# A larger first fill of expert weights, eight experts at fixed positions, and a step of four at the end of a mixture-of-experts layer

## The edit

The first four gate and up loads shift by two places in the ring. The gate tiles of experts 0 and 1 now go to two places outside it: one over the buffers of the expert outputs (`yhi`, `ylo`), one over `xn`, both idle until the first pair has its products. The two ring places that this frees take the gate tiles of experts 4 and 5. Experts 4 to 7 get fixed positions too, so their loads need no sorted order, and they form a second group of two PAIR steps. The last group is now two steps of QUAD; the four down tiles of its last step are loaded as halves of 512 columns, first all right halves, then all left ones, and their products, the combine and the final arithmetic follow half by half. The turning of the slots moves from before the first gate_up to behind it, and the last quarter of the first gather is no longer waited for in full. To make room, the routing buffers move over `rsb`.

```diff
@@ -41,13 +41,14 @@
 ROWS = 40
 CAP = 64
 SMALL = 32
-N_FIXED, N_BIG = 4, 40
+N_FIXED, N_BIG = 8, 40
 PAIR, QUAD = 2, 4
 ROUNDS = 1 + (NST * P - SMALL + CAP - 1) // CAP
 EW = KD * FE
 SLOT = 3 * EW
 NSLOT = 4
 NTILE = 3 * NSLOT
+EARLY = 2
 CT = 4
 MR = P // CT * (CT - 1) + NST
 MW = D // CT
...
@@ -141,6 +142,28 @@
         gb = sb("gb", [P, NST, D])
 
 
+        over_rsb = ExitStack()
+        sc = sb("sc", [P, NST, NE], where=over_rsb)
...
-        count_col = sb("count_col", [NE, 1], where=sorting)
-        rank_col = sb("rank_col", [NE, 1], where=sorting)
-        over = sb("over", [1, NE], where=sorting)
-        sorting.close()
+        over_y = ExitStack()
+        slots_turned = sb("slots_turned", [NE, 4, P], where=over_y)
+        over_y.close()
+        over_y = ExitStack()
+        early_tile = [sb("early_tile0", [P, EW], where=over_y), xn]
+        over_y.close()
         yhi = sb("yhi", [P, 2, 512], F32R, where=late)
         ylo = sb("ylo", [P, 2, 512], F32R, where=late)
         chosen = sb("chosen", [P, NST, NE], F32R, where=late)
...
@@ -443,6 +449,22 @@
         def load_of(kind, par, n_load):
             return n_load + par if kind == QUAD else n_load
 
+        def slot_of(i):
+            return (i - EARLY) % NTILE
+
+        def weights_of(kind, par, part, j, opening):
+
+            i = tile_of(kind, par, part, j)
+            return early_tile[i][:, 0:EW] if opening and i < EARLY else tile(slot_of(i))
+
+        def weights_ready(pe, kind, par, part, j, n_load, opening):
+
+            i, load = tile_of(kind, par, part, j), load_of(kind, par, n_load)
+            if opening and i < EARLY:
+                pe.wait_ge(early_loaded[i], 16)
+            else:
+                pe.wait_ge(tile_loaded[slot_of(i)], load * 16 + (16 if i >= EARLY else 0))
+
         block = ctx.enter_context(nc.Block())
 
 
...
+            def load_early(i):
+                sp.dma_start(early_tile[i][:, 0:EW], gate_dram[i]).then_inc(early_loaded[i], 16)
 
             for i in range(N_LOADS - 4, N_LOADS):
                 chunk_free(i)
-            load_tile(0, 0, 0)
-            load_tile(1, 0, 1)
-            load_tile(2, 1, 0)
-            load_tile(3, 1, 1)
+            for part in (1, 2):
+                for j in range(2):
+                    load_tile(tile_of(PAIR, 0, part, j), part, j)
 
             product(sp, "nd1_2")
             sp.dma_start(ws[:, 0:EW].rearrange("p (k f) -> p k f", k=KD),
@@ -493,16 +517,20 @@
             sp.dma_start(ws[:, EW:2 * EW].rearrange("p (k f) -> p k f", k=KD),
                          t["ws_up"][0].rearrange("(k p) f -> p k f", k=KD)).then_inc(ws_loaded, 16)
             sp.wait_ge(wout_half_used, 1)
-            load_tile(4, 2, 0)
-            load_tile(5, 2, 1)
-            for j in range(2):
-                load_tile(tile_of(PAIR, 1, 1, j), 1, 2 + j)
-            product(sp, "y1_1")
             for part in (0, 2):
                 for j in range(2):
                     load_tile(tile_of(PAIR, 1, part, j), part, 2 + j)
+            sp.wait_ge(hm_ready, 2)
+            sp.wait_ge(state_out, 16 * 6)
+            load_early(0)
+            product(sp, "y1_1")
+            for j in range(2):
+                load_tile(tile_of(PAIR, 1, 1, j), 1, 2 + j)
+            product(sp, "x2T3")
+            load_early(1)
+            for j in range(2):
+                load_tile(tile_of(PAIR, 0, 0, j), 0, 4 + j)
             sp.wait_ge(x1_ready, 4)
-            sp.wait_ge(state_out, 16 * 6)
             sp.dma_start(ws[:, 2 * EW:3 * EW], t["ws_down"][0].rearrange("(p j) n -> p (j n)", j=JF)).then_inc(ws_loaded, 16)
 
             def expert_at(position):
-                for two in range(NTILE // 2):
+            def load_columns(i, e, h):
+
+                w = slice(512 * h, 512 * h + 512)
+                ins = sp.dma_start(tile(slot_of(i)).rearrange("p (j n) -> p j n", j=JF)[:, :, w],
+                                   down_dram[e].rearrange("p (j n) -> p j n", j=JF)[:, :, w])
+                ins.then_inc(last_columns if h == 1 else tile_loaded[slot_of(i)], 16)
+
+            def refill(before, n, kind, position, last=False, fixed=False):
+
+                experts = [position + j if fixed else expert_at(position + j) for j in range(NSLOT)]
+                if last:
+                    for two in range(4):
+                        released(before, n, two)
+                        load_tile(2 * two, two // 2, experts[2 * (two % 2)])
+                        load_tile(2 * two + 1, two // 2, experts[2 * (two % 2) + 1])
+                    released(before, n, 4)
+                    for h in (1, 0):
+                        for j in range(NSLOT):
+                            load_columns(tile_of(QUAD, 1, 2, j), experts[j], h)
+                    return
+                for two in range(EARLY // 2 if fixed else 0, NTILE // 2):
                     released(before, n, two)
                     part, j = (two // 2, 2 * (two % 2)) if kind == QUAD else (two % 3, 2 * (two // 3))
                     load_tile(2 * two, part, experts[j])
                     load_tile(2 * two + 1, part, experts[j + 1])
 
+            refill(PAIR, 0, PAIR, 4, fixed=True)
             sp.wait_ge(order_ready, 1)
             for it in range(TURNS):
-                refill(PAIR, 10 * it, QUAD, 24 * it + 4)
-                refill(QUAD, 10 * it + 2, QUAD, 24 * it + 8)
-                refill(QUAD, 10 * it + 3, PAIR, 24 * it + 12)
+                refill(PAIR, 10 * it + 2, QUAD, 24 * it + 8)
+                refill(QUAD, 10 * it + 4, QUAD, 24 * it + 12)
+                refill(QUAD, 10 * it + 5, PAIR, 24 * it + 16)
                 for i in range(3):
-                    refill(PAIR, 10 * it + 4 + 2 * i, PAIR, 24 * it + 16 + 4 * i)
-            refill(PAIR, STEPS - 6, QUAD, NE - 12)
-            refill(QUAD, STEPS - 4, QUAD, NE - 8)
-            refill(QUAD, STEPS - 3, PAIR, NE - 4)
+                    refill(PAIR, 10 * it + 6 + 2 * i, PAIR, 24 * it + 20 + 4 * i)
+            refill(PAIR, STEPS - 4, QUAD, NE - 8)
+            refill(QUAD, STEPS - 2, QUAD, NE - 4, last=True)
 
             def refill_round(r):
...
@@ -1102,26 +1148,29 @@
                              start=(s == 0), stop=(s == 1))
                 ins.then_inc(t_filled, 1)
 
-            def gate_up(kind, par, n, n_load, group):
+            def gate_up(kind, par, n, n_load, group, opening=False):
 
                 w = P // kind
                 if par == 0:
-                    pe.wait_ge(x_copied, group * 4 + 4)
+                    pe.wait_ge(x_copied, group * 4 + (3 if opening else 4))
                     pe.wait_ge(t_copied, n + 1)
                 for part in range(2):
                     for j in range(kind):
-                        pe.wait_ge(tile_loaded[tile_of(kind, par, part, j)], load_of(kind, par, n_load) * 16 + 16)
+                        weights_ready(pe, kind, par, part, j, n_load, opening)
                     for k in range(KD):
+                        if opening and par == 0 and part == 0 and k == 6:
+                            pe.wait_ge(x_copied, group * 4 + 4)
                         for j in range(kind):
-                            weights = tile(tile_of(kind, par, part, j)).rearrange("p (k f) -> p k f", k=KD)
+                            weights = weights_of(kind, par, part, j, opening).rearrange("p (k f) -> p k f", k=KD)
                             slots = slice(par * P + j * w, par * P + (j + 1) * w)
                             ins = mm(bank[6][j * w:(j + 1) * w, part * FE:(part + 1) * FE], xe[:, k, slots],
                                      weights[:, k, :], start=(k == 0), stop=(k == KD - 1))
                     ins.then_inc((gate_used, e_filled)[part], 1)
 
-            def combine(par, n_pair, first=False, final=False):
-
-                for i, n in enumerate((1, 0)):
+            def combine(par, n_pair, first=False, final=False, halves=(0, 1)):
+
+                for i in halves:
+                    n = 1 - i
                     pe.wait_ge(y_hi, n_pair * 2 + (i + 1))
                     pe.wait_ge(y_lo, n_pair * 2 + (i + 1))
                     for s in range(NST):
@@ -1133,12 +1182,17 @@
                 if not final:
                     ins.then_inc(c_used, 1)
 
-            def down(kind, par, n, n_load, group, last):
+            def down(kind, par, n, n_load, group, last, ends=False):
                 w = P // kind
                 for i, h in enumerate((1, 0)):
+                    if ends and i == 0:
+                        pe.wait_ge(last_columns, 16 * NSLOT)
+                    elif ends:
+                        combine(par, n, final=True, halves=(0,))
+                    if i == (1 if ends else 0):
+                        for j in range(kind):
+                            weights_ready(pe, kind, par, 2, j, n_load, False)
                     if i == 0:
-                        for j in range(kind):
```

(143 more changed lines are left out.)

31 lines of the change are left out of this document (5 added, 26 removed).

## The program it belongs to

```python
scores = sigmoid(t @ router_w)                      # 256 x 64
biased = scores + router_bias
grp_score = sum(top_k(biased by groups of 8, 2))
... best 4 of 8 groups, then the best 8 experts of those
gate = top_w / sum(top_w) * 2.5                     # 8 of 64 columns filled for a token
a = silu(t @ w_gate[e]) * (t @ w_up[e])             # w_gate, w_up: 1024 x 256 for each e
y = sum over e of (a * gate[:, e]) @ w_down[e]      # w_down: 256 x 1024
y += (silu(t @ ws_gate) * (t @ ws_up)) @ ws_down    # shared expert
x = x + g2 * y
```

## Where the time went without the edit

| | |
|---|---|
| median of three runs | 664.58 us |
| profiled execution, its own time and its span | 665.88 us, 664.0 us |
| TensorE busy, mean granted clock | 588.1 us (89%), 0.955 |
| bytes moved, mean rate | 252.56 MB, 380 GB/s |
| rate from 180 to 200 us, and from 300 to 400 us | 172 GB/s, 421 GB/s |
| rate from 644 to 646 us, and from 646 to 648 us | 201 GB/s, 25 GB/s |
| first tile load after the first fill issued | 190.4 us |
| first gate_up of the first step | 186.64 to 193.7 us |
| down product of the first step ends, of the second | 199.4 us, about 216.4 us |
| chain that ended last, by engine | PE 64%, DMA 29%, ACT 2%, DVE 2% |

### One profiled run, no edit

How to read it: one execution, slowest core, us unless ns; L and a number is a source line. 1 busy time by engine, 2 the same in 40 slices (tenths; PEclk the granted TensorE clock), 3 DMA queues, 4 the chain that set the end, 5 groups by cost and what they waited for, 6 DMA issues and landing times.

```text
span 664.0 us, 11048 instructions
## 1 busy us (share of the span) xinstructions
PE 588.1 (89%) x4524; PEld 412.9 (62%) x4524; DVE 211.5 (32%) x472; ACT 166.6 (25%) x298; POOL 29.2 (4%) x76
## 2 busy tenths in 40 slices
PE   0689999999899969899999958799999999857984
PEld 0478777778777546576676725566767667424652
DVE  0296867787622201212122212012121212120113
ACT  3163626663522102121212211021212121110210
POOL 1240210010100000000000000000000000000000
PEclk9979999999699989999999988899999999886998
DMA  8997599979849999999999999999999999999971
GB/s 326 383 329 305 207 365 389 410 290 399 341 185 422 366 422 422 421 420 420 420 421 421 420 422 420 420 420 420 420 421 420 421 420 422 419 421 420 422 329 68
DMA packets 47687, 252.56 MB, mean 380 GB/s; under 512 B 5752, under 2 KB 8960, under 8 KB 22800
## 3 DMA queue, kind: packets, MB, share of 16 engines
q1 hardware_dynamic: 45408, 246.50, 91.5%
q0 software_dynamic: 1840, 4.21, 2.0%
q10 hardware_dynamic: 384, 1.08, 0.4%
HBM read 250.06 MB, written 1.72 MB: 379 GB/s over the span
## 4 chain that ended last, share of the span: by engine, by line
PE 64%; DMA 29%; ACT 2%; DVE 2%; SPq 1%; issue 1%; DVEq 0%; ACTq 0%; POOLq 0%
DMA ring<-in_w_up 22%; PE bank L1118 22%; PE bank L1150 10%; PE bank L1092 6%; PE bank L1129 6%; DMA ring<-in_w_mod 4%; PE bank L779 3%; PE bank L775 3%; PE bank L783 3%; PE bank L720 2%; DMA dec<-max_rows 1%; DMA ring<-in_w_in 1%; PE bank L971 1%; PE bank L973 1%; PE bank L1057 1%; PE bank L972 1%
## 5 line engine op out<-in xcount | busy, mean ns | idle before, releaser
L1118 PE MATMUL bank<-ring,xe 128*64 128x256 f32 (+1 forms) x2048 | 197.2, 405 | 32.9 <-DMA ring<-in_w_up 27.5
L1118 PEld LDWEIGHTS bank<-ring,xe 128*64 128x64 f32 (+1 forms) x2048 | 132.7, 134 | 103.4 <-issue 60.8
L1150 PE MATMUL bank<-ring,actT 128*64 128x512 f32 (+1 forms) x512 | 98.3, 626 | 8.0 <-DMA ring<-in_w_down 4.4
L2053 DVE TENSOR_TENSOR act_e<-bank,sil 128x256 f32<-128x256 f32 x26 | 11.0, 425 | 200.8 <-ACT sil L1505 200.8
L2062 DVE SCALAR_TENSOR_TENSOR ylo<-bank,gslot,yhi 128x512 fp32r<-128x512 f32 x52 | 39.0, 751 | 87.7 <-ACT yhi L1510 87.7
L1510 ACT ACTIVATE yhi<-bank,gslot 128x512 fp32r<-128x512 f32 x52 | 35.7, 687 | 122.0 <-PE bank L1150 122.0
L1505 ACT ACTIVATE sil<-bank 128x256 f32<-128x256 f32 x26 | 10.0, 384 | 216.5 <-PE bank L1118 216.5
L1150 PEld LDWEIGHTS bank<-ring,actT 128*64 128x64 f32 (+1 forms) x512 | 30.5, 131 | 54.2 <-issue 53.2
L1092 PE MATMUL bank<-pone,hhi 128*128 128x256 f32 x204 | 50.9, 288 | 0.0
L1092 PE MATMUL bank<-pone,hlo 128*128 128x256 f32 x204 | 49.9, 283 | 0.0
L1129 PE MATMUL bank<-yhi,ptone 128*128 128x512 f32 x104 | 44.0, 423 | 0.5 <-DVE ylo L2062 0.5
(11 more groups left out here) (331 smaller groups left out, 606.5 us busy)
## 6 DMA issues: line engine op xcount, KB each, us to landing
ring<-in_w_gate SPq DMA_DIRECT2D x64, 1024.0 KB, 18.8
ring<-in_w_up SPq DMA_DIRECT2D x64, 1024.0 KB, 20.0
ring<-in_w_down SPq DMA_DIRECT2D x64, 1024.0 KB, 18.6
ring<-in_w_mod SPq DMA_DIRECT2D x12, 2048.0 KB, 13.1
ring<-in_w_in SPq DMA_DIRECT2D x5, 2048.0 KB, 16.4
ring<-in_w_out SPq DMA_DIRECT2D x2, 2048.0 KB, 17.4
ring<-in_w_in SPq DMA_DIRECT2D x1, 1024.0 KB, 6.8
gb<-g_rows POOLq DMA_DIRECT2D x1, 1024.0 KB, 8.3
```

Source lines behind the costliest of these rows:

```text
L1118: ins = mm(bank[6][j * w:(j + 1) * w, part * FE:(part + 1) * FE], xe[:, k, slots], weights[:, k, :], start=(k == 0), stop=(k == KD - 1))
L1150: ins = mm(bank[4 + h][j * w:(j + 1) * w, :], actT[:, f, j * w:(j + 1) * w], weights[:, f, 512 * h:512 * h + 512], start=(f == 0), stop=(f ...
```

## A guess before measuring

The weight stream at 421 GB/s was taken to hold the kernel from about 192 to 641 us. Sum: 664.6 - 6.6 (end) + 1.0 (later stream end) + 1.0 (columns) = 660.0 us, range 657.3 to 663.4.

## Timing with the edit

Run time stayed within half a per cent, down by 0.36%.

The changed kernel takes 662.02 us, the median of 20 runs (660.78 to 664.45), against 664.63 us for the kernel before in 20 runs of its own (662.98 to 666.22). The ratio is 0.9964, with a 95% interval of 0.9955 to 0.9974: 2.6 us by the medians, 1.7 to 3.0 us by the interval. The direction was forecast, and 660.0 us was the forecast time.

What follows compares the result with a forecast made beforehand.

Steps and rivals of the forecast that it cites:

- Point 1: Front: two tiles more ahead fill 5.0 us, but the first refill waits 3.5 us longer and both orders meet at one release.
- the first hole: Front: the stream is empty until the first gate tiles are released at 190.4 us; 172 GB/s from 180 to 200 us.
- Point 2: Stream's end: net about 1.0 us later, after the front's lead, the nearer release and a hole in the second pair group.
- holes of 1.4 us in the second pair group: Second pair group after the front: tiles released step by step, without a step of four's reserve, leave another 1.4 us hole.
- a release 0.4 us nearer: Second step's down product: the moved turning of the slots brings its release of tiles only some 0.4 us nearer.
- Point 3: Last down tiles: loading by columns in 2 KB runs, priced at 380 GB/s, costs 1.0 us over 4 MB.
- Point 4: End: half a down product, combining, arithmetic and the last store follow the last bytes, together 11.4 us, 6.6 us less.
- The clock's fall: Last step of four: TensorE waits, its clock falls for the down and combine products, 3 us more; slower overall had chance 0.08.
- the forecast 18 us: End of the kernel before: the last byte lands near 646 us and the span ends 18 us later.

## Review

### Why the direction was right and the gain was smaller than forecast

**The main cause of the gain is the new end: a step of four whose down tiles come last and by columns, so that the tiles on which the end depends, the last up tiles, land far ahead of the last bytes.** Neither before nor after is the last byte on the chain that ends last. Before, the last up tiles land at 643.15 us, 4.1 us ahead of the last bytes at about 647.2 us, and 20.9 us of work stand behind them. After, they land at 634.40 us, 10.8 us ahead of the last bytes at about 645.2 us, with 24.6 us behind them: four down tiles follow them in the stream instead of two. So they come 6.7 us earlier against the end of the stream, and 3.7 us more work follows, 1.7 us of it because one product ran in part at the lower clock. Counted from the last byte, 16.8 us follow before and 13.8 us after. That is 3.0 us less, and 1.0 us of it is paid for by the slower loads. In the second profiled execution of the changed kernel, with a span of 662.4 us, the up tiles came 10.0 us ahead of the last bytes (about 647.0 us) and 25.4 us followed them, so it was only 1.4 us less.

The times bear this cause out, and not these sizes. With the last tiles loaded whole and the end not split into halves, the kernel took 0.9996 of its time before (0.9979 to 1.0012), where the whole change took 0.9964 (0.9955 to 0.9974) and 0.9969 (0.9957 to 0.9980): without the columns no gain is left that the runs can show. There TensorE waited 2.53 us for the whole down tiles and began their product at 644.52 us, where with the columns the right half began at 642.78 us. With all of the change but the two early tiles it took 0.9979 (0.9966 to 0.9993), about 1.4 us less. The front's own share is small: with the old end behind it, it gave 0.9990 (0.9971 to 1.0009), which the runs don't tell from nothing.

**Point 1: the lead of two tiles would be spent by the second step's down product. Borne out by the traces.** The prediction said that 5.0 us of stream in the first hole would be given back, since the refill starts at the end of the up product and both orders meet where the second step's down product frees its tiles. The stream's empty time from 160 to 250 us is the sum of each stretch times one minus its rate over 421 GB/s. It was 14.4 us before. With the front alone changed it was 14.0 us, and in the second profile of the full change also 14.0 us. With all but the two early tiles it was 14.2 us. So 0.5 us was left of 5.0 us. The measured hole of 4.8 us between 190 and 200 us, and smaller ones later, took the rest. These four profiles have the same low clock ahead of the first step (0.58 to 0.62 from 170 to 180 us), so they can be compared. The times settle it less well: without the two early tiles the kernel was 0.7 to 1.0 us slower by the ratios, with overlapping intervals, which excludes 5 us and not a microsecond.

**Point 2: the stream would end 1.0 us later, by holes of 1.4 us in the second pair group less a release 0.4 us nearer. Mis-sized.** From 225 to 250 us there is a hole of 0.6 us (411 GB/s, against 423 before). The release is not nearer. Counted from the load that follows the first half of the output weights, the first gate_up started 35.6 us later before (186.6 less 151.0) and 34.9 us later with the same clock after (185.3 less 150.4), but the tiles that the second step's down product frees were reloaded 65.5 us behind that load in both (216.46 less 151.01, 215.81 less 150.36). The stream thus lost no time on balance but won some 0.5 us. What won it beyond the 0.2 us that the two tiles brought in the traces is not shown.

**Point 3: loads by columns would cost 1.0 us. Right.** The halves moved 383 GB/s where whole tiles moved 421, or 425 from 630 to 636 us with the last tiles whole. 4 MB take 10.0 us at 421 and 11.0 us at 383. In two other profiles with these loads the same 4 us moved 372 and 387 GB/s, which makes it 1.3 and 0.9 us. The 380 GB/s by which it was priced came from packets of 3.5 KB in the mean (14.34 MB in 4112), where the halves are runs of 2 KB, so its nearness is in part luck.

**Point 4: the end would be 11.4 us long behind the last byte, 6.6 us less than before. This step failed.** The sum itself held: from the start of the last half of the down product, at 647.46 us, to the end of the span it is 11.5 us. What failed is the assumption that this half starts when its bytes arrive. It started 2.3 us later. Two things held it, and neither is a load of down tiles:

- The chain runs from the last up tiles, which land at 634.4 us. TensorE waited 4.26 us for them. The granted clock was 1.00 when the product began and 0.50 from 636 to 639 us: 5.35 us for a product that takes 3.66 us at 2.4 GHz. The Trainium skill, in TensorE: Matmul & The Clock Gate, under "Part 1: The HAM clock gate", says that the array runs at 1.2 or 2.4 GHz according to how busy it has been; the trace agrees, with the granted clock at 0.50 or 1.00 and 5.35 to 3.66 us for the same 64 instructions. With TensorE kept busy through its waits the clock stayed at 1.00, the product took 3.66 us and the kernel 1.4 us less (661.14 to 662.54 us). The clock's fall was named in the prediction as a way to be slower, for the down products, and not put into the sum; it came one product earlier.
- In the traces TensorE and VectorE take their instructions in the order of the program. The combine of the right half stands ahead of the left half's product, and the right half's final arithmetic ahead of the left half's `ylo`. With this order turned round the left half began 2.4 us sooner after the last up product's start and then waited 0.33 us for its columns. The kernel took 661.37 us, 0.65 to 1.2 us less than the changed kernel's two medians, but the intervals of the ratios overlap, so what the order costs is not settled.

With the clock held up, the left half started when its columns were there (649.15 us, bytes until about 648.7 us), and the rest took 11.6 us. So 11.4 us was a lower bound that holds only when the columns are the last thing to come.

The rest of the miss is in the reading of the profile before. The last byte was put near 646 us, with two up tiles as the last to arrive. The up tiles had landed at 643.15 us, and it was down tiles that still moved at 25 GB/s until about 647.2 us. Of the forecast 18 us behind the last byte, 16.8 were there. Together, 2.3 us of late start and 1.2 us of misread start make 3.5 us less gain at the end, against 1.5 us more at the front: 3.0 us at the end, less 1.0 us for the columns, and 0.5 us at the front give 2.5 us. The forecast was 4.6 us, and 2.6 us was measured. That the sum comes out so near is partly luck: with the 1.4 us of the second profile in place of 3.0, it gives 0.9 us, where 1.8 to 2.1 us were measured beside it. It is luck, too, that the errors at the end and at the front had opposite signs; with the error at the end alone the time would have come to 663.5 us.

What stays open is how the gain divides. The parts measured alone, 0.7 us for the front and 1.4 us for the rest, add up to 2.1 us, near the 2.1 to 2.4 us of the whole by its ratios, but the interval of the front's share holds zero.

### What to carry to other kernels

Before crediting a shorter tail behind the last bytes, walk the chain from every group of tiles that the last step needs, and not only from the last one: the tail is the longest of these chains, with the products that follow a wait taken at the clock that the trace shows for such products. A larger first fill gains only what it still leads by at the next place where both orders wait for the same release. When the two profiled executions lie at opposite ends of their kernels' spread, compare times first and explain the medians' difference, not that of the spans.

### What the runs showed of the hardware

The same program ran with a granted clock of 0.91 from 170 to 180 us in one profile and 0.61 in another, with no difference in its instructions. The first gate_up stood 33.6 us behind the load named above in the one (183.9 less 150.3) and 34.9 us in the other, and the spans were 659.0 and 662.4 us. The shift of 1.3 us is half of the effect studied here. It does not go by that one stretch alone: with busy-work added only at the end, the kernel had 0.66 there and yet 33.5 us (185.6 less 152.1); its granted clock was 1.00 from 165 to 170 us, where the profile with 34.9 us had 0.75. The other 2.1 us between the spans are 0.8 us behind the last up tiles and 1.3 us ahead of them that these runs don't explain.

In the last two steps of four of the profile after, each of the four products that TensorE had waited 2.0 to 4.7 us for took 5.3 to 5.7 us, and the one without a wait 3.66 us. The last up product before took 3.67 us, after a wait of 2.26 us, with a granted clock of 1.00 throughout. So a wait of about 2 us came with a fall of the clock in one place and not in the other. From 600 to 630 us of the profile after, the stream moved 419 to 420 GB/s through such slow products, so nothing there shows that they cost time; at the end one is on the chain.

The stream held 421 GB/s from 300 to 640 us of the profile before. The Trainium skill, in DMA: Bandwidth & Descriptors, under "Where 436 GB/s comes from", puts the ceiling of the ports at 435 GB/s, and the trace agrees in that 421 GB/s lie below it. The same section of the Trainium skill says that transfers from HBM are bound at about 358 GB/s for a core, which this trace goes above: here the measurement decides.
